# Output product on unnormalised rows, its two halves scaled as they leave; softmax division on ScalarE

### What does this kernel compute?

```python
def rmsnorm(x, g): ...   # x / sqrt(mean(x*x) + eps) * g

attn_out = mla_group(...)          # 8 heads, 512 tokens x 512
conv_out = conv_group(...)         # depthwise conv, layer norm, silu: 512 x 512
mixed = jnp.concatenate([rmsnorm(attn_out, g_out_attn[l]),
                         rmsnorm(conv_out, g_out_conv[l])], axis=-1)
h = h + mixed @ w_out[l]           # 512 x 1024 by 1024 x 1024
h = h + peer_ffn(rmsnorm(h, g_ffn_norm[l]), ...)
```

### What was edited?

The attention's scores come out negated: the queries are scaled by -DQ^-0.5 as they are written in `front`, so the mask adds a large positive number, the row minimum serves as the exponential's bias as it is, and the multiplication that made the bias is gone. The division of the probabilities goes from VectorE to ScalarE. The factor of the convolution's norm is kept in a buffer of its own, the multiplication by it in `mla` is gone; so is the attention's whole norm there. In `peer`, ScalarE (instead of VectorE) makes the high part of each row block with the gain in it, VectorE the low part with the gain, the convolution's blocks first. The attention's factor is made in `peer`: squares on ScalarE, their sum on GpSimd, one product with ones on TensorE behind the second output tile. Each output tile takes two banks, one for each half of the sum, three such pairs in turn; as a tile leaves, VectorE multiplies each bank by its factor and adds both to the residual: four operations instead of one. An output tile's banks are handed back after the two multiplications.

```diff
@@ front @@
-                sp.dma_start(kit.tri[:, :], t["c_tri"]).then_inc(side, 16)
+                sp.dma_start(kit.tri[:, :], t["c_tri2"]).then_inc(side, 16)
...
-                                           slot[e % 2 * NOPE:(e % 2 + 1) * NOPE, e // 2, :], ACT.Copy).then_inc(act_steps, 1)
+                                           slot[e % 2 * NOPE:(e % 2 + 1) * NOPE, e // 2, :], ACT.Copy,
+                                           scale=-DQ ** -0.5).then_inc(act_steps, 1)
...
-                            own.step(dve.tensor_tensor(rot[:, e, 0:SEQ], slot[:, e, :], tab[:, NMETA:T1], ALU.mult))
+                            own.step(dve.scalar_tensor_tensor(out=rot[:, e, 0:SEQ], in0=slot[:, e, :], scalar=-DQ ** -0.5,
+                                                              in1=tab[:, NMETA:T1], op0=ALU.mult, op1=ALU.mult))
@@ Attention.on_act @@
-                               ACT.Exp, bias=self.nm[:, n % 4:n % 4 + 1], scale=x["scale"],
+                               ACT.Exp, bias=self.nm[:, n % 4:n % 4 + 1], scale=-1.0,
                                accum_out=self.ls[:, n % 4:n % 4 + 1]).then_inc(s["exped"], 1)
+            if 0 <= n - 1 < n_items:
+                m = n - 1
+                pr = self.pr[:, m % self.R, 0:it[m]["hi"] - it[m]["lo"]]
+                act.wait_ge(s["inverted"], m + 1)
+                act.activation(pr, pr, ACT.Copy, scale=self.rl[:, m % 4:m % 4 + 1]).then_inc(s["scaled"], 1)
@@ Attention.on_dve @@
-                own.step(dve.reciprocal(self.rl[:, c], self.ls[:, c]))
-                turned_over = own.n
+                if m >= 4:
+                    dve.wait_ge(s["scaled"], m - 3)
+                dve.reciprocal(self.rl[:, c], self.ls[:, c]).then_inc(s["inverted"], 1)
             if n < n_items:
                 cn = slice(n % 4, n % 4 + 1)
                 dve.wait_ge(own.sem, masked)
-                if self.negated:
-                    dve.tensor_reduce(self.nm[:, cn], S[:, x["lo"]:x["hi"]], AX, ALU.min).then_inc(s["maxed"], 1)
-                else:
-                    own.link(dve.tensor_reduce(self.mx[:, cn], S[:, x["lo"]:x["hi"]], AX, ALU.max))
-                    dve.tensor_scalar(self.nm[:, cn], self.mx[:, cn], -x["scale"], None, ALU.mult)\
-                       .then_inc(s["maxed"], 1)
-            if 0 <= m < n_items:
-                y = it[m]
-                dve.wait_ge(own.sem, turned_over)
-                pr = self.pr[:, m % self.R, 0:y["hi"] - y["lo"]]
-                if y["gate"] is None:
-                    dve.tensor_scalar(pr, pr, self.rl[:, c], None, ALU.mult).then_inc(s["scaled"], 1)
...
+                dve.tensor_reduce(self.nm[:, cn], S[:, x["lo"]:x["hi"]], AX, ALU.min).then_inc(s["maxed"], 1)
@@ mla @@
-        attn = st.sb("attnT", [P, CT, SEQ])
+        attn = io["mixT"]
...
-                an.on_pe(pe)
...
-                an.on_act(act)
...
+                def factor():
+                    dve.wait_ge(cn.root, 1)
+                    dve.reciprocal(cn.rs, cn.rs).then_inc(cn.out, 1)
+                    dve.wait_ge(cn.out, 1)
...
-                         first + 10: lambda: cn.variance(dve), first + 12: lambda: cn.finish(dve, own)}
+                         first + 10: lambda: cn.variance(dve), first + 12: factor}
...
-                an.on_dve(dve, own)
@@ peer @@
+        an = Late(st, "an", lambda j: io["mixT"][:, j, :], CT, EPS1, lambda j: kit.gain("g_out_attn", j), ps[:, 5, :],
+                  bufs=an_bufs)
+        ORDER = list(range(CT, 2 * CT)) + list(range(CT))
+        PAIRS = (0, 2, 6)
+
+        def output(n):
+
+            def by(pe, whi, wlo):
+                at = PAIRS[n % 3]
+                if n >= 3:
+                    pe.wait_ge(o_free, n - 2)
+                for x, k in enumerate(ORDER):
+                    pe.wait_ge(mix_split, x + 1)
+                    c = slice(k * P, (k + 1) * P)
+                    mm = product(pe, ps[:, at + x // CT, :], (whi[:, c], wlo[:, c]), mix.pair(slice(None), k),
+                                 x % CT == 0, x % CT == CT - 1)
+                return mm
+            return by
+
-        tiles = [tile(("o", n), lambda k: [mix.pair(slice(None), k)], need=(mix_split, lambda k: k + 1)) for n in range(DT)]
+        tiles = [tile(("o", n), by=output(n)) for n in range(DT)]
...
-        lin = SplitLinear(st, one_bank_slots(ps, 0, 4), tiles, kit.part("peer"))
+        lin = SplitLinear(st, one_bank_slots(ps, 6, 2) + one_bank_slots(ps, 0, 2), tiles, kit.part("peer"))
@@ peer, gpsimd @@
+                an.on_pool(pool, 0, 2)
+                lin.ring.split_to(pool, 3)
+                an.on_pool(pool, 2, CT)
                 for n in range(DT):
-                    lin.ring.split_to(pool, n + 3)
+                    lin.ring.split_to(pool, n + 4)
                     fn.on_pool(pool, n, n + 1)
@@ peer, tensor @@
-                lin.run(pe, lambda n: n < DT + 2)
+                lin.run(pe, lambda n: n < 2)
+                an.on_pe(pe)
+                lin.run(pe, lambda n: 2 <= n < DT)
+                pe.wait_ge(o_free, DT - 2)
+                lin.run(pe, lambda n: DT <= n < DT + 2)
                 fn.on_pe(pe)
+                pe.wait_ge(o_free, DT - 1)
                 lin.run(pe, lambda n: n >= DT + 2)
@@ peer, scalar @@
+                for k in ORDER:
+                    g = kit.gain("g_out_attn", k) if k < CT else kit.gain("g_out_conv", k - CT)
+                    act.activation(mix.hi[:, k, :], io["mixT"][:, k, :], ACT.Copy, scale=g).then_inc(mix_high, 1)
+                lin.ring.round_to(act, 3)
+                an.on_act(act, 0, CT)
+                lin.ring.round_to(act, 4)
+                an.root_on_act(act)
                 for n in range(DT):
-                    lin.ring.round_to(act, n + 3)
+                    lin.ring.round_to(act, n + 4)
                     fn.high_on_act(act, raw, n, n + 1)
                     fn.on_act(act, n, n + 1)
@@ peer, vector @@
-                mix.write_all(dve, own, io["mixT"], DT, mix_split)
+                for x, k in enumerate(ORDER):
+                    dve.wait_ge(mix_high, x + 1)
+                    g = kit.gain("g_out_attn", k) if k < CT else kit.gain("g_out_conv", k - CT)
+                    dve.scalar_tensor_tensor(out=mix.lo[:, k, :], in0=io["mixT"][:, k, :], scalar=g,
+                                             in1=mix.hi[:, k, :].bitcast(F32), op0=ALU.mult, op1=ALU.subtract)\
+                       .then_inc(mix_split, 1)
+                an.root_on_dve(dve)
                 for n in range(DT):
-                    slot, free = lin.arrived(dve, ("o", n))
-                    dve.tensor_tensor(kit.real(n), kit.real(n), slot[:, 0, :], ALU.add).then_inc(hsum, 1)
+                    lin.ring.done_by(dve, n + 1)
+                    bank, x, y = PAIRS[n % 3], otmp[:, 0, :], otmp[:, 1, :]
+                    own.link(dve.tensor_tensor(x, ps[:, bank + 1, :], an.rs[:, :], ALU.mult))
+                    dve.tensor_tensor(y, ps[:, bank, :], io["conv_rs"][:, :], ALU.mult).then_inc(o_free, 1)
+                    own.link(dve.tensor_tensor(x, x, kit.real(n), ALU.add))
+                    dve.wait_ge(o_free, n + 1)
+                    dve.tensor_tensor(kit.real(n), x, y, ALU.add).then_inc(hsum, 1)
                     dve.wait_ge(hsum, n + 1)
-                    dve.nop().then_inc(free, 1)
```

More of the change, by code:

```diff
@@ L904, with __init__ @@
 class Attention:
-    def __init__(self, st, items, s_slots, pt_slots, o_slots, pcols, flush, lag=2, negated=False):
+    def __init__(self, st, items, s_slots, pt_slots, o_slots, pcols, flush, lag=2):
         self.items, self.st = items, st
@@ L917, in __init__ @@
         self.S, self.PT, self.O, self.flush = s_slots, pt_slots, o_slots, flush
-        self.lag, self.negated = lag, negated
+        self.lag = lag
         self.R = lag + 2
@@ L922, in __init__ @@
         n = len(items)
-        self.mx = st.sb("mx", [P, 4])
         self.nm = st.sb("nm", [P, 4])
@@ L926, in __init__ @@
         self.rl = st.sb("rl", [P, 4])
-        names = ("scored", "maxed", "exped", "scaled", "turned", "copied", "summed", "flushed", "steps", "extra")
+        names = ("scored", "maxed", "exped", "inverted", "scaled", "turned", "copied", "summed", "flushed", "steps", "extra")
         self.s = {k: st.sem(k) for k in names}
@@ L1028, in on_dve @@
                 dve.wait_ge(own.sem, masked)
-                if self.negated:
-                    dve.tensor_reduce(self.nm[:, cn], S[:, x["lo"]:x["hi"]], AX, ALU.min).then_inc(s["maxed"], 1)
-                else:
-                    own.link(dve.tensor_reduce(self.mx[:, cn], S[:, x["lo"]:x["hi"]], AX, ALU.max))
-                    dve.tensor_scalar(self.nm[:, cn], self.mx[:, cn], -x["scale"], None, ALU.mult)\
-                       .then_inc(s["maxed"], 1)
-            if 0 <= m < n_items:
-                y = it[m]
-                dve.wait_ge(own.sem, turned_over)
-                pr = self.pr[:, m % self.R, 0:y["hi"] - y["lo"]]
-                if y["gate"] is None:
```

(19 more changed lines are left out.)

### Where does the old version spend its time?

One profiled execution on the slowest core, in us unless ns is written; L12 is line 12 of the kernel. 1 busy time (PEld: TensorE's weight loads), 2 busy tenths in 40 slices (PEclk: granted clock), 3 DMA queues, 4 the chain that ended last, 5 costly groups with the idle time before them and its releaser, 6 DMA issues. The chain is left out here.

```text
span 3169.1 us, 39273 instructions
## 1 busy us (share of the span) xinstructions
PE 3032.6 (96%) x15114; PEld 2599.6 (82%) x15114; DVE 1827.5 (58%) x3183; ACT 983.7 (31%) x1550; POOL 834.1 (26%) x563
## 2 busy tenths in 40 slices
PE   8796999999999999999999999999989899899998
PEld 7553888989899989999999787888878898778886
DVE  6785479999996377777777573332041355333311
ACT  4324334334343222222222323222222366332221
POOL 3100500000000131111110554444442345444442
PEclk9757999999999999999999999999989699999999
DMA  3000245666666798888886232333332000222332
GB/s 128 30 1 27 87 132 178 189 185 188 187 187 208 262 319 301 307 277 306 304 306 216 74 100 75 99 100 100 95 104 83 4 1 1 74 80 95 102 96 73
DMA packets 192222, 450.10 MB, mean 142 GB/s; under 512 B 15860, under 2 KB 106868, under 8 KB 191780
## 3 DMA queue, kind: packets, MB, share of 16 engines
q1 hardware_dynamic: 173460, 378.37, 37.3%
q0 software_dynamic: 18432, 67.12, 6.1%
q10 hardware_dynamic: 144, 2.10, 0.2%
HBM read 386.11 MB, written 60.82 MB: 141 GB/s over the span
## 5 line engine op out<-in xcount | busy, mean ns | idle before, releaser
L262 ACT ACTIVATE w_hi<-w 128x1024 fp32r<-128x1024 f32 (+3 forms) x485 | 507.1, 1047 | 1309.8 <-PE peer_psum L309 502.3
L272 POOL TENSOR_TENSOR w_lo<-w,w_hi 128x1024 fp32r<-128x1024 f32 (+3 forms) x229 | 539.9, 2368 | 878.4 <-ACT w_hi L262 878.4
L272 DVE TENSOR_TENSOR w_lo<-w,w_hi 128x1024 fp32r<-128x1024 f32 x256 | 314.0, 1227 | 235.3 <-ACT w_hi L262 231.9
L307 PE MATMUL peer_psum<-xn_hi,w_hi 128*128 128x448 f32 x1024 | 381.7, 373 | 1.4 <-DVE w_lo L272 1.4
L307 PE MATMUL peer_psum<-peer_w_hi,w_hi 128*128 128x448 f32 x1024 | 377.6, 369 | 0.9 <-ACT peer_act_out L1517 0.7
L309 PE MATMUL peer_psum<-peer_w_hi,w_lo 128*128 128x448 f32 x1024 | 376.8, 368 | 0.0
L308 PE MATMUL peer_psum<-peer_w_lo,w_hi 128*128 128x448 f32 x1024 | 376.8, 368 | 0.0
L308 PE MATMUL peer_psum<-xn_lo,w_hi 128*128 128x448 f32 x1024 | 375.6, 367 | 0.0
L309 PE MATMUL peer_psum<-xn_hi,w_lo 128*128 128x448 f32 x1024 | 375.6, 367 | 0.0
L1372 POOL DMA_INDIRECT peer_gathered<-in_peer_u,peer_chosen_here x64 | 70.6, 1104 | 884.3 <-DMA peer_gate<-peer_gates_out 626.5
L307 PE MATMUL ffn_psum<-ffn_hn_hi,w_hi 128*128 128x512 f32 x704 | 276.1, 392 | 10.5 <-DVE ffn_hn_lo L579 6.7
(11 more groups left out here) (413 smaller groups left out, 5717.5 us busy)
## 6 DMA issues: line engine op xcount, KB each, us to landing
w<-in_peer_uT SPq DMA_DIRECT2D x128, 512.0 KB
w<-in_peer_v SPq DMA_DIRECT2D x128, 512.0 KB
w<-in_f_w_gu SPq DMA_DIRECT2D x88, 512.0 KB
peer_act<-peer_act_out SPq DMA_DIRECT2D x128, 224.0 KB
peer_gate<-peer_gates_out SPq DMA_DIRECT2D x14, 2048.0 KB, 10.0
peer_gates<-peer_gate SPq DMA_DIRECT2D x32, 896.0 KB, 5.4
peer_act_in<-peer_act SPq DMA_DIRECT2D x128, 224.0 KB
w<-in_f_w_down SPq DMA_DIRECT2D x32, 512.0 KB
```

The source lines that it names most:

```text
L262: act.activation(self.hi[:, x, 0:c], self.buf[:, x, 0:c], ACT.Copy).then_inc(self.rounded, 1)
L272: eng.tensor_tensor(self.lo[:, x, 0:c], self.buf[:, x, 0:c], self.hi[:, x, 0:c].bitcast(F32), ALU.subtract).then_inc(self.split, 1)
L307: pe.matmul(out, w[0], x[0], start=start, stop=False)
```

### What were the times without the change?

| | us |
|---|---|
| median of 3 runs | 3160.27 |
| lowest, highest | 3156.45, 3161.38 |
| the profiled execution's own time | 3170.87 |
| its span | 3169.1 |
| PE busy (share of the span) | 3032.6 (96%) |
| DVE busy | 1827.5 (58%) |
| ACT busy | 983.7 (31%) |
| POOL busy | 834.1 (26%) |

### What was predicted before the run?

The prediction took TensorE to bound the kernel nearly everywhere except the seam between attention and output product, where VectorE's serial chain does. Its terms, -13.1 - 2.5 + 3.5 = -12.1 us, gave 3148 us, range 3140 to 3156.

### Did it help?

Run time stayed within half a per cent, down by 0.26%.

Over 19 runs each, the changed kernel takes 3150.69 us (median) and the kernel before 3161.38 us. The medians lie 10.7 us apart; the ratio worked out from all runs is 0.9974, 95% interval 0.9962 to 0.9987, so 8.2 us less (0.0026 x 3161), with 4.1 to 12.0 us as the bounds of the interval. The text goes by the ratio. The profiled execution has a span of 3161.7 us against 3169.1 us.

What follows compares the result with a forecast made beforehand.

Steps and rivals of the forecast that it cites:

- The seam, -13.1 us: Between attention and output product: VectorE's serial chain shortens while TensorE idles, so the next stage begins 13.1 us earlier.
- The attention, -2.5 us: First half of the attention: some 0.4 us off each of a dozen steps, 2.5 us counted of about 5.
- The output product, +3.5 us: Output product: late factor, extra matmul and VectorE's added work behind the last tile cost 3.5 us together.
- The rival that the forecast named: Attention loop: ScalarE's division costs 0.8 us in each of 32 items, giving 3174 us; slower by over 0.2% had 0.05.

### Why was the prediction right in sign and range, and which terms were wrong?

The forecast was 3148 us, a gain of 12.1 us, out of three terms: -13.1 us at the seam between the attention stage and the output product, -2.5 us in the attention, +3.5 us in the output product. Measured are 3150.69 us and a gain of 8.2 us (ratio 0.9974, 0.9962 to 0.9987). The range held it, and that is in part luck: the seam came out as forecast, but the attention gave 2.9 us more than its term and the output and query products cost 10.1 us more than theirs. Had only the second been off, the same sum would have come to -2.0 us, 3158 us, outside the range of 3140 to 3156.

**The main cause.** The change shortens the way to the output product by taking work off VectorE there: 13 us at the end of the attention stage and 7.6 us inside it. It then gives 13.6 us back in the output and query products, where the stretch from the output stage's begin to the last query tiles leaving their banks grew from 93.7 to 107.2 us, and 2.2 us at the end of the attention. Of the 13.6 us, 8.2 come from VectorE's additions: with both operands in SBUF they took up to 2.8 us while GpSimd worked, and not 0.69, and with one operand in PSUM the 8.2 us were gone. With the attention's part alone the kernel took 3153.74 us (0.9979); with the norms and the output product alone it took 3166.51 us (1.0011, 0.9990 to 1.0032), with 13.2 us won and 13.7 us lost in its trace. So the gain that is left is the attention's, and the shorter end of the attention stage and the new output product cancel.

**The seam, -13.1 us: right.** The step said that VectorE's multiplication by the convolution's factor and the whole attention norm leave the end of the stage. From the last mask (the last of VectorE's 32 additions of the mask to the scores) to the output stage it was 32.2 us before and 19.0 us with the norms' part alone (-13.2), and 34.4 against 21.3 us with the attention's part in both (-13.1).

**The attention, -2.5 us: mis-sized.** The step took 0.4 us off each of a dozen steps and halved that, since the division on ScalarE is a longer way to the turning. The saving per step was right (7.6 us over 20 steps, 0.38 us each), the count was not: VectorE has convolution taps in 21 steps, and 18 of the 20 measured ones became 0.2 to 0.6 us shorter. The halving was wrong too: the first 20 steps took 83.4 to 84.0 us in every kernel with the new attention and 91.5 us in both with the old. At the end there is a price: from the last mask to the next stage it is 2.2 us longer with the attention's part alone (34.4 against 32.2 us). ScalarE's longer chain is the likely reason, as two divisions of 0.72 us now stand between its last exponential and the root of the convolution's norm; no run tests that by itself. Net some 5.4 us (7.6 less 2.2); with the attention's part alone the stage began 7.7 us earlier, which has the shifts of the last 11 steps in it.

**The output product, +3.5 us: the step that failed, 13.6 us.** The step said that four operations of 0.69 us and the low part fit into the 5.44 us in which TensorE makes a tile, so that only 0.5 us would be seen behind the last tile. The parts ahead of that were right: the attention's factor came 21 us into the stage, as forecast, and TensorE began the query product 51.7 us into the stage (333.27 less 281.58) instead of 49.1, +2.6 us against 3 forecast. What failed is the time of the additions. Each reads two operands from SBUF. With GpSimd at work they took 1.17 and 2.78 us on the fourth tile, not 0.69, and at least one of them was so held up in 6 tiles of 8; with GpSimd idle, on the first tile, they took 0.68 and 0.69 us. VectorE so needed 6.0 us per tile, never worked off the two tiles by which it began late, and TensorE stood 7.9 us in the first query tiles and ran its next matmuls at half clock (granted clock 0.50 from 343 to 348 us, 1.00 in the query product before the change). From the query product's start to the last query tiles leaving it took 55.6 us in place of 44.6, +11.0 us. All of that lies in the first two query tiles: the norm's product with ones, which stands behind them, came 21.9 us into the query product in place of 10.9, and from there to the last mark it is 33.7 us in both.

For 8.2 of the 13.6 us this is shown, not only argued: with the same four operations, but each addition reading one operand from PSUM, all additions took 0.68 to 0.69 us, the wait fell to 1.0 us, the stretch was 8.2 us shorter, and the kernel took 3139.08 us (0.9950, 0.9930 to 0.9970, which just overlaps the changed kernel's own interval). The 5.3 us that are left of the 13.6 (99.0 against 93.7) lie near the forecast of 3.5. The low part still read two SBUF operands there and took 1.26 us, not 0.75. The late factor is the other condition: without it (the attention's norm left out) the stretch was 7.0 us shorter and the kernel took 3141.81 us (0.9955), with the additions still at 2.7 us and TensorE still waiting 4.6 us.

GpSimd's own splits of the weights show the other side of it: 2.79 to 2.86 us on the five tiles where such an addition was already running as the split began, 2.39 us where the split began first (that addition took 2.81 us), and 2.38 to 2.41 us throughout the output tiles with the additions that read PSUM. The Trainium skill, page "SBUF — State Buffer", section "SBUF: two separate sides", states that a VectorE operation with two SBUF inputs and a GpSimd operation that reads SBUF exclude each other for the whole instruction, whichever started first; the page "GPSIMD Engine Reference", section "1. Specifications", lists VectorE instructions with two SBUF inputs among those that contend with GpSimd. By that rule an addition that starts behind the beginning of a 2.4 us split ends about one addition after it, and this trace agrees: 318.94 to 321.72 us against a split that ended at 321.17 us. The rival that the forecast named, 0.8 us lost to ScalarE's division in each of the 32 attention steps (26 us in all), did not come about: the first 20 steps became 7.6 us shorter, the last 11 did not grow, and only the 2.2 us at the stage's end can be laid to it.

The terms as measured: -13.1 at the seam, -7.6 and +2.2 in the attention, +13.6 in the products, -4.9 us in sum; the whole kernel's -8.2 us has an interval of 4.1 to 12.0 us, which holds it. The single pair of traces shows -10.1 us at the last query tiles, because it has another 5.0 us in the attention's last 11 steps that also move between traces of the same code.

### What carries over to other kernels?

Price an elementwise operation of VectorE by where its operands lie and by what GpSimd does in that time, not by its size alone: four operations that fit under TensorE's 5.44 us with 0.69 us apiece did not fit when one took 2.8 us. When a product leaves PSUM in several steps, try to keep one operand of each step in PSUM; here that brought the additions back to 0.69 us. When a factor is made late and the work behind it is to catch up, ask for the pace of the catching up: at 6.0 us a tile against 5.44 there was none, and the lateness came back as 7.9 us of waiting in the query product, with TensorE at half clock behind it.

### What did the runs show of the hardware?

- An addition of 128x512 f32 on VectorE with both operands in SBUF took 0.68 us with GpSimd idle and up to 2.81 us with it busy; with one operand in PSUM it took 0.68 to 0.69 us throughout.
- Writing back into the bank that is read costs no more than writing to SBUF: 0.70 against 0.69 us.
- Within one and the same attention code, the last 11 steps took 50.2 or 53.8 us in different traces (51.9 or 55.2 us in the old code), with the granted clock going between its two levels, 0.50 and 1.00 of full, at other moments.
- A 128x1024 split on GpSimd took 2.38 to 2.41 us beside additions with a PSUM operand and up to 2.86 us when it began while an addition with two SBUF operands was running.
